# Mixer gate rows through DRAM, and the next chunk's weights made before the state sums

### What is the reference?

```python
def step(carry, inp):                       # one chunk of L tokens, 4 heads
    C, n, m = carry
    qc, kc, vc, ic, fc = inp
    b = jnp.cumsum(fc, axis=1)
    a = b + m[:, None, :]
    Dm = jnp.where(mask, b[:, :, None, :] - b[:, None, :, :] + ic[:, None, :, :], -jnp.inf)
    mt = jnp.maximum(a, jnp.max(Dm, axis=2))
    w_inter = jnp.exp(a - mt)
    W = jnp.exp(Dm - mt[:, :, None, :])
    s = jnp.einsum('bthd,bshd->btsh', qc, kc) * W
    num = jnp.einsum('btsh,bshv->bthv', s, vc) + w_inter[..., None] * jnp.einsum('bthd,bhdv->bthv', qc, C)
    den = jnp.sum(s, axis=2) + w_inter * jnp.einsum('bthd,bhd->bth', qc, n)
    h = num / jnp.maximum(jnp.abs(den), jnp.exp(-mt))[..., None]
    wL = W[:, -1]
    iL = w_inter[:, -1]
    C_new = iL[..., None, None] * C + jnp.einsum('bsh,bshd,bshv->bhdv', wL, kc, vc)
    n_new = iL[..., None] * n + jnp.einsum('bsh,bshd->bhd', wL, kc)
    return (C_new, n_new, mt[:, -1]), h
```

### What does the change do?

SyncE copies rows R_W and R_WI to a DRAM buffer, and each chunk's part of them is read back with 128 partitions at the same address, into free parts of `hf[0]` and `rinv`. TensorE's `weights` and `spread` go. Those transfers stand in SyncE's program between the loads of the input projection and those of the output projection: the first four output loads stand behind a wait for the rows, one for the copy's landing and the first broadcast; the fifth behind the broadcasts of chunk 1; the last three behind those of chunk 3. VectorE's `chunk_weights(c + 1)` moves from behind `chunk_scales(c)` to behind `chunk_dens(c)`. Some waits on TensorE move.

```diff
--- before.py
+++ after.py
@@ -294,6 +294,10 @@
 
             return ps[:, q:q + 2, 0:2 * (DV + 1)].rearrange("p b (h x) -> p b h x", h=2)
 
+        row_copy = nc.dram_tensor("row_copy", (2, H, TP), F32, kind="Internal").ap()
+        w_bc = hf[0][:, 32:32 + H * L].rearrange("p (h t) -> p h t", h=H)
+        wi_bc = rinv[:, 32:32 + H * L].rearrange("p (h t) -> p h t", h=H)
+
         def halves(t2d):
 
             return t2d.rearrange("p (h t) -> p h t", h=2)
@@ -344,7 +348,7 @@
         @block.sync
         def _(sp):
             raw_ready = [sem(f"raw_ready{n}") for n in range(4)]
-            lo_done = sem("lo_done")
+            lo_done, evac_ = sem("lo_done"), sem("evac")
 
             sp.dma_start(const[:, 0:C_LEVEL], a["consts"][:, 0:C_LEVEL]).then_inc(sem("const_in"), 16)
             for c in range(NC):
@@ -393,7 +397,34 @@
             load_blocks(w_in, U_IN + TURN[Z_MQ], 2, COL_MQ)
             load_blocks(w_in, U_IN + TURN[Z_MO], 2, COL_MO, COL_GG - COL_MO)
             load_blocks(w_in, U_IN + TURN[Z_MV], 1, COL_MQ + 1024)
-            load_blocks(w_out, U_OUT, 2, 0)
+            def load_out(k):
+
+                load((U_OUT + k) % 4, w_out[:, :, 128 * k:128 * k + 128], U_OUT + k - 3)
+
+            def broadcast(dst, n, c, done):
+
+                sp.dma_start(dst, row_copy[n:n + 1, :, c * L:(c + 1) * L].broadcast_to([128, H, L])).then_inc(done, 16)
+
+            sp.wait_ge(sem("rows_exp"), 3)
+            sp.wait_ge(sem("levels_done"), 1)
+            for n, r in enumerate((R_W, R_WI)):
+                sp.dma_start(row_copy[n], rows[:, r, 0:TP]).then_inc(sem("rows_out"), 16)
+            sp.wait_ge(sem("rows_out"), 32)
+            broadcast(w_bc, 0, 0, sem("w_in"))
+            for k in range(4):
+                load_out(k)
+            sp.wait_ge(evac_, B_IN + NZ)
+            broadcast(wi_bc, 1, 1, sem("wi_in"))
+            for c in range(1, NC):
+                sp.wait_ge(sem("w_arg"), c)
+                broadcast(w_bc, 0, c, sem("w_in"))
+                if c > 1:
+                    sp.wait_ge(sem("q_in_done"), c - 1)
+                    broadcast(wi_bc, 1, c, sem("wi_in"))
+                if c == 1:
+                    load_out(4)
+            for k in range(5, ND):
+                load_out(k)
             for u in range(16):
                 w, c, kt = (wk, wv)[u // 8], (u // 4) % 2, 2 * (u % 4)
                 load((U_KV + u) % 4, w[:, kt:kt + 2, 512 * c:512 * c + 512], U_KV + u - 3)
@@ -1339,18 +1370,20 @@
 
             def chunk_weights(c):
 
-                dve.wait_ge(sem("w_mm"), c + 1)
+                dve.wait_ge(sem("w_in"), 16 * (c + 1))
                 if c:
                     dve.wait_ge(sem("p_done"), c)
                 for h in range(H):
-                    ins = dve.scalar_tensor_tensor(out=ew[:, h, :], in0=ps[:, 6, h * L:(h + 1) * L],
+                    ins = dve.scalar_tensor_tensor(out=ew[:, h, :], in0=w_bc[:, h, :],
                                                    scalar=cols[:, c, 0, h:h + 1], in1=causal, op0=ALU.add, op1=ALU.min)
                 ins.then_inc(sem("w_arg"), 1)
 
             def chunk_queries(c):
 
-                dve.wait_ge(sem("wi_mm"), c)
-                dve.tensor_tensor(q_in[:, :, :], by_head(7), z[:, Z_MQ:Z_MQ + H, c * L:(c + 1) * L], ALU.mult)\
+                dve.wait_ge(sem("wi_in"), 16 * c)
+                if c > 1:
+                    dve.wait_ge(sem("num_mm"), c)
+                dve.tensor_tensor(q_in[:, :, :], wi_bc, z[:, Z_MQ:Z_MQ + H, c * L:(c + 1) * L], ALU.mult)\
                    .then_inc(sem("q_in_done"), 1)
 
             def chunk_products(c):
@@ -1486,13 +1519,14 @@
             split(U_OUT + 1)
             for c in range(NC):
                 chunk_dens(c)
+                if c + 1 < NC:
+                    chunk_weights(c + 1)
                 state_mlstm(c)
                 dve.wait_ge(sem("ss_done"), c + 1)
                 dve.tensor_tensor(ss8[:, 0:H], ss8[:, 0:H], rden2[:, :], ALU.mult).then_inc(sem("ssr_done"), 1)
                 state_gla(c)
                 chunk_scales(c)
                 if c + 1 < NC:
-                    chunk_weights(c + 1)
                     chunk_queries(c + 1)
                     chunk_products(c + 1)
                 else:
@@ -1927,27 +1961,11 @@
                     ins.then_inc(sem("cols_mm"), 1)
 
 
-            def spread(bank, r, tt, n):
-
-                for h in range(H):
-                    ins = mm(ps[:, bank, h * n:h * n + n], sel[:, h, :], rows[:, r, tt])
-                return ins
-
             def to_tokens(bank, zb, blocks_, tt, n):
 
                 for h in range(blocks_):
                     ins = pe.transpose(ps[0:n, bank, h * 128:h * 128 + 128], z[:, zb + h, tt], ident)
                 return ins
-
-            def weights(c):
-
-                tt = slice(c * L, (c + 1) * L)
-                if c:
-                    pe.wait_ge(sem("gk_done"), c)
-                spread(6, R_W, tt, L).then_inc(sem("w_mm"), 1)
-                if c:
-                    pe.wait_ge(sem("gv_done"), c)
-                    spread(7, R_WI, tt, L).then_inc(sem("wi_mm"), 1)
 
             def scores_and_keys(c):
 
@@ -1965,10 +1983,11 @@
                 if c:
                     pe.wait_ge(sem("gs_done"), c)
                 to_tokens(5, Z_MV, 4, tt, L).then_inc(sem("v_mm"), 1)
-                pe.wait_ge(sem("w_arg"), c + 1)
+                if c:
+                    pe.wait_ge(sem("gk_done"), c)
                 to_tokens(6, Z_GK, 2, tt, L).then_inc(sem("gk_mm"), 1)
                 if c:
-                    pe.wait_ge(sem("q_in_done"), c)
+                    pe.wait_ge(sem("gv_done"), c)
                 to_tokens(7, Z_GV, 4, tt, L).then_inc(sem("gv_mm"), 1)
 
             def outputs(c):
@@ -1982,6 +2001,9 @@
                     dst = sums(0)[:, h // 2, h % 2, :]
                     ins = mm(dst, pw[:, h, :], v1_tok[:, h, :], True, c == 0)
                     if c:
+                        if h == 0:
+                            pe.wait_ge(sem("q_in_done"), c)
+                            pe.wait_ge(sem("cn_done"), c)
                         ins = mm(dst, q_in[:, h, :], cn_st[:, h, :], False, True)
                 ins.then_inc(sem("num_mm"), 1)
                 pe.wait_ge(sem("gv_done"), c + 1)
@@ -2082,7 +2104,6 @@
                 ins.then_inc(sem("upd_mm"), 1)
 
             pe.wait_ge(sem("cols_made"), 1)
-            weights(0)
             pe.wait_ge(evac, B_IN + NZ)
             scores_and_keys(0)
             pe.wait_ge(sem("tok_set"), 1)
@@ -2091,7 +2112,6 @@
                 outputs(c)
                 states(c)
                 if c + 1 < NC:
-                    weights(c + 1)
                     scores_and_keys(c + 1)
                 else:
                     sample_tokens()
```

### Where does the old version spend its time?

One profiled execution on the slowest core, in us unless ns is written; L12 is line 12 of the kernel. 1 busy time (PEld: TensorE's weight loads), 2 busy tenths in 40 slices (PEclk: granted clock), 3 DMA queues, 4 the chain that ended last, 5 costly groups with the idle time before them and its releaser, 6 DMA issues.

```text
span 1345.6 us, 25778 instructions
## 1 busy us (share of the span) xinstructions
PE 1326.9 (99%) x11027; PEld 1290.4 (96%) x11027; DVE 665.8 (49%) x906; ACT 430.1 (32%) x647; POOL 41.8 (3%) x64
## 2 busy tenths in 40 slices
PE   8999999999999999999999999999999999999998
PEld 8999999999999999998888898889999999999998
DVE  5444454443333367667766534535544445443333
ACT  6222222222223143236534613323322222222222
POOL 1000000000000000002111000100000000000000
PEclk9999999999999999999999999999999999999998
DMA  6332323223323323324146664523232232322221
GB/s 199 95 89 83 94 79 93 85 77 87 86 74 94 82 78 93 80 79 127 31 124 186 207 227 148 222 93 94 80 93 88 84 94 80 91 83 89 87 71 67
DMA packets 208137, 138.32 MB, mean 103 GB/s; under 512 B 6550, under 2 KB 196224, under 8 KB 208068
## 3 DMA queue, kind: packets, MB, share of 16 engines
q1 hardware_dynamic: 200240, 109.88, 28.2%
q0 software_dynamic: 7664, 27.27, 6.0%
q10 hardware_dynamic: 164, 0.16, 0.0%
HBM read 129.41 MB, written 7.88 MB: 102 GB/s over the span
## 4 chain that ended last, share of the span: by engine, by line
PE 93%; DVE 4%; ACT 2%; issue 1%; DMA 0%; DVEq 0%; ACTq 0%
PE ps L1743 91%; PE ps L2188 1%; DVE lv_qk L1172 0%; PE ps L2292 0%; ACT w_hi L552 0%; DVE w_lo L990 0%; DVE xn_lo L1008 0%; DVE lv_acc L1186 0%; PE ps L2217 0%; DVE s_st L1400 0%; DVE ym_tok L1412 0%; DMA const<-in_consts 0%; DVE cn_st L1385 0%; DVE ew L1346 0%; DVE lv_e L1156 0%
## 5 line engine op out<-in xcount | busy, mean ns | idle before, releaser
L1743 PE MATMUL ps<-xn_hi,w_hi 128*128 128x272 f32 x2144 | 447.2, 289 | 0.7 <-ACT xn_hi L574 0.7
L1743 PE MATMUL ps<-xn_hi,w_lo 128*128 128x272 f32 x2144 | 444.1, 288 | 0.0
L1743 PE MATMUL ps<-xn_lo,w_hi 128*128 128x272 f32 x2144 | 442.6, 287 | 0.6 <-DVE xn_lo L1008 0.6
L552 ACT ACTIVATE w_hi<-raw 128x1024 fp32r<-128x1024 f32 x206 | 218.1, 1059 | 642.5 <-PE ps L1743 642.5
L990 DVE TENSOR_TENSOR w_lo<-raw,w_hi 128x1024 fp32r<-128x1024 f32 x206 | 252.4, 1225 | 201.6 <-ACT w_hi L552 200.5
L1743 PEld LDWEIGHTS ps<-xn_hi,w_hi 128*128 128x128 f32 x2144 | 336.1, 188 | 2.0 <-DVE w_lo L990 0.9
L1743 PEld LDWEIGHTS ps<-xn_hi,w_lo 128*128 128x128 f32 x2144 | 337.7, 189 | 0.0
L1743 PEld LDWEIGHTS ps<-xn_lo,w_hi 128*128 128x128 f32 x2144 | 336.0, 188 | 1.0 <-DVE xn_lo L1008 0.8
L1743 PE MATMUL ps<-h_hi,w_hi 128*128 128x272 f32 (+1 forms) x704 | 149.5, 289 | 0.0
L1743 PE MATMUL ps<-h_hi,w_lo 128*128 128x272 f32 (+1 forms) x704 | 149.0, 288 | 0.0
L1743 PE MATMUL ps<-h_lo,w_hi 128*128 128x272 f32 (+1 forms) x704 | 148.5, 287 | 0.0
(11 more groups left out here) (349 smaller groups left out, 1091.5 us busy)
## 6 DMA issues: line engine op xcount, KB each, us to landing
raw<-in_ffn_w_gate SPq DMA_DIRECT2D x44, 512.0 KB, 3.8
raw<-in_ffn_w_up SPq DMA_DIRECT2D x44, 512.0 KB, 3.8
raw<-in_w_in SPq DMA_DIRECT2D x29, 512.0 KB, 3.8
raw<-in_ffn_w_down SPq DMA_DIRECT2D x32, 448.0 KB, 3.7
raw<-in_ffn_w_down SPq DMA_DIRECT2D x16, 512.0 KB, 3.9
kv<-in_cache_mem_k POOLq DMA_DIRECT2D x6, 1024.0 KB, 6.0
kv<-in_cache_mem_v POOLq DMA_DIRECT2D x6, 1024.0 KB, 6.8
raw<-in_w_out SPq DMA_DIRECT2D x8, 512.0 KB, 4.1
```

What stands on the lines that cost most here:

```text
L552: act.activation(w_hi[u0 % 2][:, :], raw[u0 % 4][:, :], ACT.Copy).then_inc(sem("hi_done"), 1)
L1743: return pe.matmul(out, lhsT, rhs, start=start, stop=stop)
```

### How fast was the old version?

| | |
|---|---|
| time, median of 3 runs | 1349.7 us (1348.61 to 1350.8) |
| the profiled execution: time, span | 1347.39 us, 1345.6 us |
| PE busy | 1326.9 us, 99% |
| DVE busy | 665.8 us, 49% |
| ACT busy | 430.1 us, 32% |
| chain that ended last | PE 93%, DVE 4%, ACT 2%, issue 1% |

### Faster or slower?

New time over old: 1.0052, so slower.

| | before | after |
|---|---|---|
| time, median | 1349.52 us (6 runs) | 1355.63 us (6 runs) |
| ratio, with its 95% interval | | 1.0052 [1.0037, 1.0068] |
| the profiled execution: time, span | 1347.39 us, 1345.6 us | 1354.88 us, 1353.0 us |
| PE busy | 1326.9 us | 1321.8 us |
| chunk to chunk (first gating product `y_raw` to the next chunk's) | 11.87, 11.87, 11.07 us | 12.01, 12.07, 11.47 us |

What follows compares the result with a forecast made beforehand. The prediction took TensorE to bound the whole span, but the chain between engines to count in the mixer's chunk loop. Late start 3.8, loop gain -1.8 and chunk 1's broadcast 0.7 made +2.7 us: 1352.4 us, range 1349.6 to 1355.0.

Steps and rivals of the forecast that it cites:

- Where the path lies: Mixer's chunk loop: TensorE waits for VectorE and ScalarE, so the chain between engines counts, not products taken off TensorE.
- The held output weights, priced at 3.8 us: Ahead of the chunk loop: first output weights land near 608.3 us, split at 604.50 before; loop starts about 3.8 us later.
- The 4.1 us: Time reckoned for a load of the first output weights, plus the broadcast ahead, after issue at about 603.5 us.
- The gain of 1.8 us in the loop: Three later chunks: 1.12 us of weights leave the stretch between scales and gating, exponential hidden; 0.6 us a chunk gained.
- Chunk 1's broadcast among the state loads, priced at 0.7 us: Chunk 1's broadcast runs while GpSimd's state loads fill the DMA engines; VectorE needs it before the state sums; costs 0.7 us.
- The sum: Whole kernel: 3.8 - 1.8 + 0.7 = +2.7 us, giving 1352.4 us, range 1349.6 to 1355.0.

### Why was the prediction wrong?

The main cause of the measured +6.1 us (1355.63 against 1349.52; +7.4 us in the span): the new DMA work was put where two streams already needed the DMA path, and either collision alone costs about the whole amount. The first is that the output weights stand behind the trip of the gate rows through DRAM; the second is that chunk 1's broadcast runs beside GpSimd's sample-state loads. With the output weights loaded ahead of the copy of the gate rows, the kernel still took 1.0051 of the time before; with the sample-state loads moved behind the broadcasts, 1.0055; with both, 1.0002 [0.9987, 1.0016]. In the changed kernel as it stands the first shows, and hides the second.

Two steps of the prediction failed. It priced the held weights at 3.8 us, and they delay the loop by 7.9 us; and it counted a gain of 1.8 us in the loop, where the loop lost 0.4 us.

- **Where the path lies.** It was said that in the chunk loop TensorE waits for VectorE and ScalarE, and that the products taken off it do not count. That holds: TensorE is busy 5.1 us less and the kernel is slower.
- **The held output weights, priced at 3.8 us.** The mechanism was right: the output loads stand in SyncE's program behind the wait for the rows, the copy's landing and a broadcast, and ScalarE and VectorE wait behind them. The term was mis-sized. The copy was quick (601.29 us issued, broadcast out at 603.08), and the loads left at 603.51 us as reckoned. But the first of them landed 6.2 us later, at 609.7 us, not 4.8. The 4.1 us was the median of loads in the kernel before; here four left one behind the other behind a 256 KB broadcast, and from 603 to 609.7 us SyncE's queue moved 1.25 MB, where the broadcast and the first load are about 0.8 (the DMA share was 1.05 from 606 to 612 us). That the loads behind it slowed the first is read from the trace; no run sent it alone. That gives ScalarE +5.24 us. Then 1.0 us more: VectorE's four scalings of `z` took 2.35 instead of 1.74 us, and the mask ahead of them 0.55 instead of 0.18, where they had slid beside GpSimd's issue of the state transfers. Then 1.6 us more up to the value tokens, for which the sum had no term: TensorE, stopped for 7.17 us, came back at a granted clock of 0.56 instead of 1.00 and needed 2.05 us in place of 1.16 for its first eight products. Together the loop starts 7.88 us late. Putting the same hold into the kernel before, with nothing else of the change, cost 7.45 us (1355.61 against 1348.16), though shared out otherwise: there the value tokens came 6.9 us late and the loop, at a lower granted clock, took 3.0 us longer.
- **The gain of 1.8 us in the loop.** This step failed. Three chunks were to gain 0.6 us each; only the way to the first gating gained, 0.3 us, and the periods behind it grew from 11.87, 11.87 and 11.07 to 12.01, 12.07 and 11.47 us. The prediction saw that the weights (1.12 us) need more room than VectorE's idle 0.80 us, but counted what they left behind as gain. Taking them away from behind the scales shortened a branch that no longer ended last. The other one did: scales, TensorE's transposes back and then of the values, ScalarE's evictions of values and keys, `y_hi`, VectorE's `y_lo`, denominators, and now the weights too, state sums, scales. In the trace VectorE goes from `y_lo` at 638.15 us to the gating at 646.42 us without idle time. Two runs show it, both with the output weights loaded first, where the periods are 12.00 and 12.06 us. With `y_hi` taken ahead of the four key evictions (1.16 us of ScalarE) the period fell to 10.97 and 11.04 us; with the weights put back behind the scales, the second period, which no broadcast held up, was 11.89 us. With both collisions out of the way the last gating came 0.2 us ahead of the kernel before: that is the gain that was put at 1.8 us.
- **Chunk 1's broadcast among the state loads, priced at 0.7 us.** In the changed kernel it costs nothing: it landed after 8.0 us, half a microsecond before VectorE, itself late, took it up. Its price is seen when the hold is gone: 7.03 us of waiting for a transfer of 256 KB that took 13.5 us beside 3 MB of state loads, and 4.5 us with those loads delayed. The prediction added the two costs; they run side by side, and the later of them counts.
- **The sum.** 3.8 - 1.8 + 0.7 = +2.7 us was forecast. What the trace shows is 7.9 at the start of the loop and +0.4 over its four chunks. Behind the mixer the delay stays at 8.4 us (ScalarE's splits at 687.16 against 678.78 us, and at 1329.80 against 1321.38 us). About 1 us of it comes back only at the end of the span, where the granted clock was 0.55 in the kernel before (1336 to 1342 us) and 0.74 after (1344 to 1350 us), a difference that no run ties to the change. The direction was right, and for a reason that was given, the held loads; the range ended at 1355.0 us and the median lies 0.6 us above it.

### What carries over to other kernels?

A transfer that is put between two loads of an in-order DMA program delays all loads behind it by its waits: look for the engine that meets those loads next, and put the loads that wait for nothing ahead of the ones that wait for a result. Before a small transfer replaces work on an engine, look at what else fills the DMA engines in the stretch where it must land; its time when little else runs (3.2 to 4.5 us here, with the state loads moved away) says little when 3 MB are on their way. And work that is moved out of one branch of a loop goes into another: add up both branches with it before counting a gain, and when an experiment removes one cause and the time stays, look for a second one that ends at the same moment.

### What did the runs show of the hardware?

- A pause of TensorE costs more than its length. After 7.17 us of nothing the granted clock was 0.56 over the next 6 us and 0.72 once more from 630 to 636 us; in the run in which it waited for the broadcast it was 0.50 from 624 to 630 us, the lower of the two levels (1.2 of 2.4 GHz). In the kernel before, where TensorE waited 1.55 us at most, it was 1.00 from 600 to 660 us; but it was 0.72 there from 660 to 666 us with TensorE busy for 5.84 of these 6 us, so a long pause is not all that stands ahead of a fall.
- VectorE's scaling by a column of gains (four instructions of 128 x 544) took 1.74 us alone, 2.35 us beside GpSimd's issue of the state transfers, and 3.27 us beside GpSimd's memsets, in the run that had moved them there. The Trainium skill, "SBUF — State Buffer", section "Who interferes with whom", says that VectorE and GpSimd share one pair of ports that one of them holds for a whole instruction, and that `tensor_scalar` can be among the instructions that want it; these three numbers agree with that.
- A 256 KB broadcast issued on SyncE's queue took 4.5 us without GpSimd's loads and 13.5 us beside them. The Trainium skill, "DMA: Bandwidth & Descriptors", section "Queues, rings and completion order", says that a DMA engine takes turns between the queues that have work for it, and that a turn is one packet. The trace of the kernel with the output loads first agrees, as far as the profile's count of packets goes: from 618 to 628 us GpSimd's queue (q0) moved 718 packets of 3.5 KB on average, and SyncE's (q1) 801 packets of 0.5 KB. So about as many turns gave SyncE's queue only 0.40 of 2.94 MB, and the late landing fits that; no run changed the size of the pieces. The changed kernel shows no such turns: from 618 to 624 us GpSimd's queue moved 505 packets and SyncE's 15, though broadcasts were issued at 618.93 and 619.99 us. Why they stood back is open. The packets by queue (packets, MB, share of 16 engines), with the output loads first and in the changed kernel:

```profile
...
q0 software_dynamic: 718, 2.53, 86.1%
q1 hardware_dynamic: 801, 0.40, 17.3%
...
q0 software_dynamic: 505, 1.72, 102.0%
q1 hardware_dynamic: 15, 0.01, 0.6%
...
```
